# Six of a norm's eight squared blocks added up on GpSimd in f32, in 36 of 40 norms

**Profiler page.** One profiled execution on the slowest core, in us unless ns is written; L12 is line 12 of the kernel. 1 busy time (PEld: TensorE's weight loads), 2 busy tenths in 40 slices (PEclk: granted clock), 3 DMA queues, 4 the chain that ended last, 5 costly groups with the idle time before them and its releaser, 6 DMA issues.

```text
span 2800.1 us, 36601 instructions; the slowest of 8 cores (2768.8 to 2800.1 us)
## 1 busy us (share of the span) xinstructions
PE 2671.5 (95%) x12628; PEld 1236.0 (44%) x12628; DVE 1349.5 (48%) x2044; ACT 895.8 (32%) x1421; POOL 219.6 (8%) x206
## 2 busy tenths in 40 slices
PE   5879999999979999999998899999999799999998
PEld 1444444444444444444444444444444444444443
DVE  2775435533465433554454653454443654445434
ACT  3554113212345311332244621232123552123113
POOL 2300000010130000000000000000000000000000
PEclk9999999999997899999999999999999999999999
DMA  9376557564556656677566566485545564538551
GB/s 213 100 173 127 84 73 151 78 90 76 107 135 172 90 69 77 118 140 127 82 124 181 147 106 85 70 181 75 77 90 136 131 155 72 81 63 168 81 76 61
DMA packets 256465, 310.90 MB, mean 111 GB/s; under 512 B 13984, under 2 KB 208672, under 8 KB 254112
## 3 DMA queue, kind: packets, MB, share of 16 engines
q0 software_dynamic: 172784, 168.44, 44.1%
q1 hardware_dynamic: 83504, 140.12, 15.9%
HBM read 415.89 MB, written 61.08 MB: 170 GB/s over the span
## 4 chain that ended last, share of the span: by engine, by line
PE 87%; DVE 5%; ACT 3%; DMA 3%; issue 2%; POOL 0%; DVEq 0%; ACTq 0%; another core or an unknown queue 0%; SPq 0%; POOLq 0%
PE ps L335 32%; PE ps L345 31%; PE ps L324 8%; PE ps L256 6%; PE ps L301 4%; PE ps L294 2%; PE ps L241 2%; DMA W<-w_in 2%; PE ps L273 1%; DVE X L542 1%; DVE VF L568 1%; ACT GP L844 1%; DVE ST L555 1%; DVE X L550 0%; DMA gad<-GP 0%
## 5 line engine op out<-in xcount | busy, mean ns | idle before, releaser
L345 PE MATMUL ps<-VF,W 128*128 128x512 bf16 x4096 | 897.4, 380 | 3.4 <-DVE VF L610 3.4
L335 PE MATMUL ps<-H,W 128*128 128x512 bf16 x4096 | 899.2, 381 | 0.0
L872 ACT ACTIVATE RT<-ps 128x512 f32<-128x512 f32 x512 | 305.7, 597 | 1174.8 <-PE ps L335 1152.1
L345 PEld LDWEIGHTS ps<-VF,W 128*128 128x128 bf16 x4096 | 400.9, 98 | 492.8 <-issue 23.0
L335 PEld LDWEIGHTS ps<-H,W 128*128 128x128 bf16 x4096 | 402.1, 98 | 487.9 <-issue 19.7
L610 DVE TENSOR_TENSOR VF<-ps,RT 128x512 bf16<-128x512 f32 x512 | 353.6, 691 | 509.4 <-ACT RT L872 509.0
L621 DVE TENSOR_TENSOR X<-ps,X 128x512 f32<-128x512 f32 x512 | 354.1, 692 | 499.6 <-PE ps L345 499.3
L256 PE MATMUL ps<-H,W 128*128 128x512 bf16 x1024 | 241.9, 392 | 49.7 <-DVE U L503 27.8
L775 ACT ACTIVATE SQN<-X 128x512 bf16<-128x512 f32 x320 | 192.3, 626 | 268.5 <-DVE X L621 148.9
L1009 POOL DMA_DIRECT2D W<-w_ff x128 | 111.9, 875 | 1837.0 <-PE ps L335 661.7
L480 DVE SCALAR_TENSOR_TENSOR H<-X,PV,NSD 128x512 bf16<-128x512 f32 x256 | 179.3, 745 | 49.7 <-ACT NSD L786 49.4
(11 more groups left out here) (69 smaller groups left out, 1186.5 us busy)
## 6 DMA issues: line engine op xcount, KB each, us to landing
W<-w_ff POOLq DMA_DIRECT2D x128, 1024.0 KB, 11.7
X<-xT SPq DMA_DIRECT2D x24, 1024.0 KB, 13.9
W<-w_out POOLq DMA_DIRECT2D x16, 1024.0 KB, 11.8
xsd<-X SPq DMA_DIRECT2D x16, 1024.0 KB, 6.7
X<-xsd SPq DMA_DIRECT2D x16, 1024.0 KB, 13.7
outT<-X SPq DMA_DIRECT2D x16, 1024.0 KB, 13.5
W<-w_in POOLq DMA_DIRECT2D x14, 1024.0 KB, 13.1
tapd<-X SPq DMA_DIRECT2D x8, 1280.0 KB, 8.0
```

What stands on the lines that cost most here:

```text
L335: ins = mm(bank(b), lhsT=W[:, slot(r), dc, (hc % 4) * 128:(hc % 4 + 1) * 128], rhs=H[:, dc, tsl(t)], start=(dc == 0), stop=(dc == 7))
L345: ins = mm(bank(b), lhsT=W[:, slot(r), hc, (dco % 4) * 128:(dco % 4 + 1) * 128], rhs=Fb[:, t % 2, hc, :], start=(hc == 0), stop=(hc == 7))
L872: activation(out=RT[:, r % 4, :], in_=bank(place["ps_ff1", s, q, t, hc]), func=AF.Relu).then_inc(*up("relu", s, q, t, hc))
```

**Old kernel.**

| | us |
|---|---|
| time, median of 3 runs | 2786.43 |
| profiled execution, its own time | 2801.15 |
| span of the profiled execution, slowest core | 2800.1 |
| TensorE matmul busy | 2671.5 (95%) |
| VectorE busy | 1349.5 (48%) |
| ScalarE busy | 895.8 (32%) |
| GpSimd busy | 219.6 (8%) |

**Task.**

```python
def rms_norm(x, g):                       # x: (8, 4096, 1024) f32
    xf = x.astype(jnp.float32)
    y = xf * lax.rsqrt(jnp.mean(xf * xf, axis=-1, keepdims=True) + EPS)
    return (y * g.astype(jnp.float32)).astype(x.dtype)

for l in range(2):
    h = rms_norm(x, norm1_g[l])
    proj = h @ w_in[l]                    # 1024 -> 2048
    ...                                   # a: gated mixing of 128-position chunks; c: conv of width 31
    x = x + concat([a, c]) @ w_out[l]     # 1024 -> 1024
    h = rms_norm(x, norm2_g[l])
    x = x + square(relu(h @ w_ff1[l])) @ w_ff2[l]   # 1024 -> 4096 -> 1024
return rms_norm(x, final_g)
```

**Modification.** In all norms but the four first ones of the first step, the squares of blocks 0 to 5 are written in f32 into three buffers of 128x512 that overlie the eight bf16 ones. GpSimd adds them up with five additions; the last one writes bf16. TensorE then does three products with ones: of the sum, and of the squares of blocks 6 and 7, which stay bf16. From block 3 on, a square waits for the addition that frees its buffer. GpSimd's additions stand in its program ahead of chosen weight loads.

```diff
+    def sq_buf(kind, s, dc):
+        if kind == "n1" and s == 0:
+            return SQN[:, dc, :]
+        if dc < 6:
+            return GV[:, (0, 1, 2, 1, 2, 1)[dc] * 512:][:, 0:512]
+        return SQN[:, 4 if dc == 6 else 7, :]
 ...
         def norm_sum(kind, s, t):
...
-            for dc in range(8):
-                pe.wait_ge(*at("sq", kind, s, t, dc))
-                ins = mm(bank(b), lhsT=ONESB[:], rhs=SQN[:, dc, :], start=(dc == 0), stop=(dc == 7))
+            if kind == "n1" and s == 0:
...
+            else:
+                pe.wait_ge(*at("sq_sum", kind, s, t, 5))
+                mm(bank(b), lhsT=ONESB[:], rhs=SQN[:, 6, :], start=True, stop=False)
+                for dc in (6, 7):
+                    pe.wait_ge(*at("sq", kind, s, t, dc))
+                    ins = mm(bank(b), lhsT=ONESB[:], rhs=sq_buf(kind, s, dc), start=False, stop=(dc == 7))
...
         def sq(kind, s, t, dc):
...
-            activation(out=SQN[:, dc, :], in_=norm_in(kind, s, t, dc), func=AF.Square).then_inc(*up("sq", kind, s, t, dc))
+            if (kind, s) != ("n1", 0) and dc >= 3:
+                act.wait_ge(*at("sq_sum", kind, s, t, min(dc, 6) - 2))
+            activation(out=sq_buf(kind, s, dc), in_=norm_in(kind, s, t, dc), func=AF.Square).then_inc(*up("sq", kind, s, t, dc))
...
+        def add_squares(kind, s, t):
+            acc = GV[:, 0:512]
+            for dc in range(1, 6):
+                pool.wait_ge(*at("sq", kind, s, t, dc))
+                if dc > 1:
+                    pool.wait_ge(*at("sq_sum", kind, s, t, dc - 1))
+                gp.tensor_tensor(out=acc if dc < 5 else SQN[:, 6, :], in0=acc, in1=sq_buf(kind, s, dc), op=ALU.add
+                                 ).then_inc(*up("sq_sum", kind, s, t, dc))
...
         for s in range(NSTEP):
             for r in range(NREQ):
...
+                freed, left = divmod(NREQ * s + r - NSLOT, NREQ)
+                for ta, tb in ((0, 1), (2, 3)):
+                    if left == r_wo(tb, 0):
+                        add_squares("n2", freed, ta)
+                    if left == r_w1(tb, 0, 0):
+                        add_squares("n2", freed, tb)
+                    if left == r_w1(tb, 3, 0):
+                        add_squares(*carried(freed, ta))
+                    if left == r_w2(tb, 3, 1):
+                        add_squares(*carried(freed, tb))
+                    for q in range(4):
+                        if freed == 1 and tb == 3 and left == r_w2(tb, q, 0):
+                            add_squares("n1", 2, q)
                 fill(s, r)
+
+        add_squares("nf", NSTEP - 1, 2)
+        add_squares("nf", NSTEP - 1, 3)
```

More of the change, by code:

```diff
@@ L238, in norm_sum @@
             b = take(("ps_ss", kind, s, t), ("ln", kind, s, t))
-            for dc in range(8):
-                pe.wait_ge(*at("sq", kind, s, t, dc))
-                ins = mm(bank(b), lhsT=ONESB[:], rhs=SQN[:, dc, :], start=(dc == 0), stop=(dc == 7))
+            if kind == "n1" and s == 0:
+                for dc in range(8):
+                    pe.wait_ge(*at("sq", kind, s, t, dc))
+                    ins = mm(bank(b), lhsT=ONESB[:], rhs=SQN[:, dc, :], start=(dc == 0), stop=(dc == 7))
+            else:
+                pe.wait_ge(*at("sq_sum", kind, s, t, 5))
+                mm(bank(b), lhsT=ONESB[:], rhs=SQN[:, 6, :], start=True, stop=False)
+                for dc in (6, 7):
+                    pe.wait_ge(*at("sq", kind, s, t, dc))
+                    ins = mm(bank(b), lhsT=ONESB[:], rhs=sq_buf(kind, s, dc), start=False, stop=(dc == 7))
             ins.then_inc(*up("ps_ss", kind, s, t))
```

**Estimate beforehand.** The prediction took TensorE to bound the kernel where the change acts; 36 us saved minus 33 us of new waits left 3 us gained, so 2784 us, range 2764 to 2808.

**After the run.** Slower: a run takes 1.2% more time than it did.

| | before | after |
|---|---|---|
| time, median us | 2787.96 | 2819.64 |
| ratio to before, 95% interval | | 1.0119 [1.0104, 1.0134] |
| span of the profiled execution, core 5, us | 2800.1 | 2814.9 |
| span of core 2, us | 2776.0 | 2814.4 |
| matmul busy, core 2, us | 2642.6 | 2631.9 |

The kernel became slower by 1.2%, about 33 us. Both medians count one slow execution among four, which the ratio leaves out. Cores 4 and 5 of the profiled execution before ran at a granted clock of 0.81 from about 850 to 990 us, which no core of the kernel after did, so core 2 is the fairer pair: 38 us more in span, with 11 us less of matmul busy time. TensorE's idle time on it grew from 133.4 to 182.5 us; a wait for GpSimd's sums, 51.9 us, is new there, and its other waits fell by 3 us together.

A forecast was written before the change was run, and what follows sets the result against it.

The forecast's parts named there:

- Five products less in 36 norms: TensorE's norm products: 180 fewer at 0.216 us save 39 us, counted as 36 because a few fall in existing waits.
- The eight norms cannot hide the chain: n2 norm of tb: five dependent GpSimd additions behind the weight load cannot fit before the norm products start.
- The wait there: TensorE at those eight norms: sum 3.2 to 5.1 us late each, 26 to 41 us of new waits, likely 33.
- the 0.92 us taken over from the bf16 multiplication of the taps: GpSimd: one addition takes 0.92 us at the tap product's rate, 4602 ns for 2560 elements.
- The forecast's limit of 1.3 us for an f32 addition: GpSimd: taps are bf16 and squares f32, so up to 1.3 us per addition was allowed, 5.1 us late.
- ScalarE's squares and its Relu come late, but eight banks cover that: ScalarE: squares wait for the additions and Relu behind them, but eight banks cover that; no loss counted.
- A lowered clock only as the strongest way to the slower side: TensorE: waits might lower its clock afterwards; named only with additions over 1.3 us as slower risk, near 2806 us.
- In most norms the additions keep up: Most norms: squares come one by one while TensorE works, and GpSimd's additions keep up; no wait counted.
- The forecast's slower case: Additions over 1.3 us or lowered clock: 7 us lost in each of eight norms, near 2806 us; slower by over 2% 0.04.

**Why the prediction was wrong: 33 us slower, where 3 us faster was forecast.**

The main cause of the outcome: in eight of the 36 norms, the second norm of a layer for the tiles 1 and 3, GpSimd's five additions stand behind a weight load that waits for the last w_out product of that tile. TensorE reaches the norm two blocks of ff1 (3.6 us) later, waits there 5.0 to 5.4 us, 41.4 us in all, and then runs for some microseconds at its lower clock, another 15 us. With these eight norms put back to eight products the kernel took 0.9947 of the time before; with only these eight changed it took 1.0181. The two effects, -15 and +50 us, add up to the measured +33 us within their intervals.

- *Five products less in 36 norms, 39 us, of which the forecast counted 36.* This held. TensorE has 180 matmuls less at 0.216 us, and 28 norms alone brought 15 us net after 11 us of waits.
- *The eight norms cannot hide the chain, because it starts behind the load.* This held, and was the right place to look.
- *The wait there: 3.2 to 5.1 us each, 26 to 41 us in all, likely 33.* The wait lies at the upper end, 8 us above the 33 that went into the sum. One addition took 1.27 to 1.28 us, not the 0.92 us taken over from the bf16 multiplication of the taps, and five with their handovers 6.90 us. The forecast's limit of 1.3 us for an f32 addition was nearly the true value. By the Trainium skill ("GPSIMD Engine Reference", section "Elementwise — side-by-side cycle accounting") an f32 addition four times as long takes 4497 ns, and an estimate from it, a quarter, is 1.12 us. The trace has 0.15 us more for one; a fixed part of each instruction would give that, but no run here varies the size.
- *ScalarE's squares and its Relu come late, but eight banks cover that.* This held: TensorE's waits for what is made from the Relu are 3.1 us in all, 3.4 us before.
- *A lowered clock only as the strongest way to the slower side.* This is the step that failed most. The clock falls after all eight waits of 5 us: the granted clock of the 20 us around them is 0.83 or 0.91 where it was 1.00. With the wait filled by 22 products that are thrown away it stays at 1.00 and the time falls by 15 us. It belonged in the sum.
- *In most norms the additions keep up.* This failed in five norms, for 10.4 us: 1.86 us at the second norm of tile 2 in each step, and 2.95 us once. For tile 2 the trace shows two additions running beside VectorE's H operations (they multiply the norm before into its tile), which take 7.40 us instead of 5.38, so that VectorE's additions to X, and then the squares, come late. The forecast had no term for that. That additions hold up H operations was tried at the tiles 1 and 3: with their additions moved ahead of the load but started only after the H operations, these took 5.38 us instead of 7.99 and the time fell by 14 us. For tile 2 itself it was not tried. The single 2.95 us falls on a norm that opens the third step, whose squares do not come one by one while TensorE works: eight of them took 4.25 us in a row before, and five additions in a row take 6.95 us. This too is read from the trace and was not tried.

The forecast's slower case, 7 us lost in each of the eight norms, is what these norms did lose: 41.4 us of waits and 15 us of clock are about 7 us each. It still ended at 2806 us, because the five other norms had no term in it either.

The sum with measured terms: -39 (products) + 41 (the eight waits) + 10 (the five others) + 15 (clock) = +27 us, against +33 us measured (interval 29 to 37). The clock's own interval, 9 to 22 us, spans what is left, and the traces point the same way: on the six cores that ran without the stretch at 0.81 before, matmul busy time fell by 20 us in the mean (11 to 27), though 39 us of products are gone. The products that are left thus took some 19 us longer, 15 of them behind the eight waits. The rest lies elsewhere, as behind the wait of 2.95 us, where the granted clock over 20 us is 0.91.

**What to carry to other kernels.**

Work handed to an idle engine costs its latency, not its busy time: look for what stands ahead of it in that engine's program, and how much work of the bounding engine lies between the last input and the place where the result is needed. Here the same additions gained 0.5% where there was room for the chain and lost 1.8% where it had to fit into 3.6 us. When a new wait of several microseconds falls on TensorE, count also what the clock costs behind it; here it was 2 us behind each wait of 5 us.

**What the runs showed of the hardware.**

- An f32 addition of 128x512 on GpSimd takes 1.27 to 1.28 us; a dependent next one starts about 0.13 us later (five in 6.90 us).
- VectorE's H operation, which reads X and the norm's factor from SBUF, is held up by such an addition: the median is 744 ns, the longest 1755 ns after the change and 2429 ns with the additions one load earlier; eight of them take 2.0 to 2.6 us longer beside two additions. VectorE's operations with one input in PSUM did not change (692 ns for the additions to X behind ff2 before and after). The Trainium skill ("SBUF — State Buffer", section "Who interferes with whom") says that a VectorE operation with two SBUF inputs contends with a GpSimd operation that reads SBUF; these runs agree.
- After a wait of 5 us TensorE did 19 matmuls in 7 us at a granted clock of 0.58. After waits of 2.4 to 3.2 us the granted clock of the 20 us around was 0.91 in four of eight cases and 1.00 in the others; after waits of 1.3 to 2.0 us it stayed at 1.00 in all eight.
